# A hybrid decoder block on one core: x laid out feature by feature by the host instead of turned on the chip

## What was changed

The host also hands over `xT`, x feature by feature with the eight columns of `norm_mix` in front. It is loaded in five parts between the weight quarters and split straight from SBUF; the transposes are gone. The row sums come from a square over all of it on ScalarE, a sum over the eight feature tiles on VectorE, and two small matmuls with ones, which also serve for both token tiles at once. The token-major x, still needed for the residual, is loaded later, and the row scale is spread after the first section. Some declarations are left out below.

```diff
@@ -41,7 +41,8 @@
 MASKED = -3.0e38
 UNIT = 2048
 SLOTS = 4
-WARM_UPS = (7, 3)
+WARM_UPS = 9
+XT_PARTS = [(0, KT + SEQ), (KT + SEQ, KT + 2 * SEQ)] + [(KT + 2 * i * SEQ, KT + 2 * (i + 1) * SEQ) for i in range(1, 4)]
 QUARTERS = 12
 
 
@@ -108,7 +108,11 @@
         gflat = gates[:].rearrange("p a k t -> p (a k t)")
         qflat = qkv[:].rearrange("p s t d -> p (s t d)")
         sq_tmp = gflat[:, 0:1024].rearrange("p (t d) -> p t d", t=TT)
-        junk_x = qflat[:, 0:1024]
+        xT_cols = qflat[:, 2048 - KT:4096]
+        nm_first = xT_cols[:, 0:KT]
+        xT_feat = xT_cols[:, KT:KT + 2048].rearrange("p (k t) -> p k t", k=KT)
+        xT_sq = gflat[:, 2048:4096].rearrange("p (k t) -> p k t", k=KT)
+        x_sums = gflat[:, 1024:1024 + SEQ]
         xn_feat = qflat[:, 4096:6144].rearrange("p (k t) -> p k t", k=KT)
         u_feat = qflat[:, 0:2048].rearrange("p (k t) -> p k t", k=KT)
         conv_feat = qflat[:, 2048:4096].rearrange("p (k t) -> p k t", k=KT)
@@ -127,7 +131,7 @@
         zb = banks[0:4]
         qkT_ps, score_ps, probsT_ps, o_ps = banks[4:8]
         tb = banks[4:8]
-        r_ps = {"x": banks[3], "h": banks[7]}
+        r_ps = {"x": banks[5], "h": banks[7]}
         upb = banks[4:6]
 
 
@@ -198,13 +204,21 @@
             def load_quarter(q):
                 sp.dma_start(raw[:, q // 4, quarter(q)], stream[q // 4, :, quarter(q)]).then_inc(quarter_landed[q], 16)
 
-            load_x(0)
+            def load_xT(i):
+                a, b = XT_PARTS[i]
+                sp.dma_start(xT_cols[:, a:b], xT[:, a:b]).then_inc(xT_landed[i], 16)
+
+            load_xT(0)
+            load_quarter(0)
+            load_xT(1)
+            load_quarter(1)
+            for i in range(2, len(XT_PARTS)):
+                load_xT(i)
+                load_quarter(2 * i - 2)
+                load_quarter(2 * i - 1)
+            for q in range(KT, QUARTERS):
+                load_quarter(q)
             sp.dma_start(prm[:], params).then_inc(prm_landed, 16)
-            load_quarter(0)
-            load_quarter(1)
-            load_x(1)
-            for q in range(2, QUARTERS):
-                load_quarter(q)
             sp.dma_start(raw[:, 3, :], stream[3, :, :]).then_inc(raw_landed[3], 16)
 
             with sp.Fori(1, U_FFN // SLOTS) as i:
@@ -213,6 +227,8 @@
                     sp.dma_start(raw[:, s, :], unit_at(i * SLOTS + s)).then_inc(raw_landed[s], 16)
 
             sp.wait_ge(feat_taken, U_OUTB - U_C)
+            load_x(0)
+            load_x(1)
             sp.dma_start(g_ffn, norm_ffn.to_broadcast([P, D])).then_inc(gffn_landed, 16)
 
 
@@ -250,11 +266,8 @@
             pool.affine_select(out=mask_bf[:], in_=mask_bf[:], compare_op=ALU.is_ge, fill=MASKED, base=0,
                                pattern=[[-1, P]], channel_multiplier=1).then_inc(ident_ready, 1)
             pool.wait_ge(half_ready, 1)
-            for t in range(TT):
-                pool.wait_ge(x_squared, t + 1)
-                pool.tensor_scalar(sst[:, t:t + 1], ssx[:, t:t + 1], 1.0 / D, EPS, ALU.mult, ALU.add).then_inc(x_rms_step, 1)
-                pool.wait_ge(x_rms_step, t + 1)
-                pool.tensor_tensor(rx[:, t:t + 1], sst[:, t:t + 1], half[:, 0:1], ALU.pow).then_inc(x_rms, 1)
+            pool.wait_ge(x_rms_step, 1)
+            pool.tensor_tensor(rx[:], sst[:], half[:, 0:TT], ALU.pow).then_inc(x_rms, 1)
             pool.wait_ge(ssq_ready, 4)
             pool.tensor_scalar(rqk[:], ssq[:], 1.0 / P, EPS, ALU.mult, ALU.add).then_inc(qk_rms_step, 1)
             pool.wait_ge(qk_rms_step, 1)
@@ -294,25 +307,20 @@
 
             act.wait_ge(half_ready, 1)
             act.activation(mx[:, 0, :], half[:, 0:2], ACT.Copy)
-            act.wait_ge(prm_landed, 16)
-            quarter_hi_part(0)
-            for b in range(4):
-                act.wait_ge(x_turned, b + 1)
-                for k in (2 * b, 2 * b + 1):
-                    ins = act.activation(acts[:, 1, 0, k, :], tb[b][:, (k % 2) * SEQ:(k % 2 + 1) * SEQ], ACT.Copy,
-                                         scale=prm[:, PC_NM + k:PC_NM + k + 1])
-                ins.then_inc(xT_hi, 1)
-                quarter_hi_part(2 * b + 1)
-                if b < 3:
-                    quarter_hi_part(2 * b + 2)
-
-            for t in range(TT):
-                for c in range(2):
-                    act.wait_ge(x_landed[t][c], 16)
-                if t:
-                    act.wait_ge(x_squared, t)
-                act.activation(junk_x, x_tok[:, t, :], ACT.Square, accum_out=ssx[:, t:t + 1]).then_inc(x_squared, 1)
-            for q in range(KT, QUARTERS):
+
+            def xT_hi_part(i):
+                act.wait_ge(xT_landed[i], 16)
+                for k in (i,) if i < 2 else (2 * i - 2, 2 * i - 1):
+                    act.activation(acts[:, 1, 0, k, :], xT_feat[:, k, :], ACT.Copy,
+                                   scale=nm_first[:, k:k + 1]).then_inc(xT_hi, 1)
+
+            for i in range(len(XT_PARTS)):
+                xT_hi_part(i)
+                for q in (i,) if i < 2 else (2 * i - 2, 2 * i - 1):
+                    quarter_hi_part(q)
+            quarter_hi_part(KT)
+            act.activation(xT_sq, xT_feat, ACT.Square).then_inc(x_squared, 1)
+            for q in range(KT + 1, QUARTERS):
                 quarter_hi_part(q)
             split_hi(3, raw_landed, 16)
 
@@ -351,9 +359,10 @@
                 act.activation(qkT[:, u % 2, 1, :], qkT_ps[:, SEQ:2 * SEQ], ACT.Copy,
                                scale=prm[:, PC_KN:PC_KN + 1]).then_inc(qkT_ready, 1)
 
-            act.wait_ge(x_rms, TT)
-            with act.Fori(0, SEC_V) as i:
-                qkv_section(i, True)
+            act.wait_ge(x_rms, 1)
+            qkv_section(0, True)
+            act.wait_ge(xn_ready, 1)
+            qkv_section(1, True)
             qkv_section(SEC_V, False)
 
 
@@ -498,9 +507,9 @@
                                   w_hi[:, q // 4, quarter(q)].bitcast(F32), ALU.subtract).then_inc(
                                       lo_ready if q % 4 == 3 else quarter_lo, 1)
 
-            def broadcast_rms(r, rms):
-
-                dve.wait_ge(rms, TT)
+            def broadcast_rms(r, rms, count):
+
+                dve.wait_ge(rms, count)
                 for t in range(TT):
                     ins = dve.tensor_scalar(diag[:, t, :], ident[:], r[:, t:t + 1], None, ALU.mult)
                 ins.then_inc(diag_ready, 1)
@@ -510,31 +519,42 @@
                 dve.tensor_copy(r_row[:], r_ps[which][:, 0:SEQ]).then_inc(r_row_ready, 1)
                 dve.wait_ge(r_row_ready, count)
 
-            dve.wait_ge(prm_landed, 16)
-            dve.wait_ge(ident_ready, 3)
-
-            quarter_lo_part(0)
-            for b in range(4):
-                dve.wait_ge(xT_hi, b + 1)
-                for k in (2 * b, 2 * b + 1):
-                    dve.scalar_tensor_tensor(out=acts[:, 1, 1, k, :], in0=tb[b][:, (k % 2) * SEQ:(k % 2 + 1) * SEQ],
-                                             scalar=prm[:, PC_NM + k:PC_NM + k + 1], in1=acts[:, 1, 0, k, :].bitcast(F32),
+            def xT_lo_part(i):
+                for k in (i,) if i < 2 else (2 * i - 2, 2 * i - 1):
+                    dve.wait_ge(xT_hi, k + 1)
+                    dve.scalar_tensor_tensor(out=acts[:, 1, 1, k, :], in0=xT_feat[:, k, :], scalar=nm_first[:, k:k + 1],
+                                             in1=acts[:, 1, 0, k, :].bitcast(F32),
                                              op0=ALU.mult, op1=ALU.subtract).then_inc(xT_ready, 1)
-                quarter_lo_part(2 * b + 1)
-                if b < 3:
-                    quarter_lo_part(2 * b + 2)
-            broadcast_rms(rx, x_rms)
+
+            for i in range(len(XT_PARTS)):
+                xT_lo_part(i)
+                for q in (i,) if i < 2 else (2 * i - 2, 2 * i - 1):
+                    quarter_lo_part(q)
             for q in range(KT, QUARTERS):
                 quarter_lo_part(q)
-            take_r_row("x", 1)
+                if q == KT + 1:
+                    dve.wait_ge(x_squared, 1)
+                    dve.tensor_reduce(x_sums, xT_sq.rearrange("p k t -> p t k"), axis=AX_X, op=ALU.add).then_inc(x_summed, 1)
             split_lo(3, 4)
-            for k in range(KT):
-                ins = dve.scalar_tensor_tensor(out=xn_feat[:, k, :], in0=tb[k // 2][:, (k % 2) * SEQ:(k % 2 + 1) * SEQ],
-                                               scalar=prm[:, PC_NM + k:PC_NM + k + 1], in1=r_row[:], op0=ALU.mult, op1=ALU.mult)
-            ins.then_inc(xn_ready, 1)
+            dve.wait_ge(x_totalled, 1)
+            dve.tensor_scalar(sst[:], banks[4][:, 0:2 * TT].rearrange("p (t a) -> p t a", a=2)[:, :, 0], 1.0 / D, EPS,
+                              ALU.mult, ALU.add).then_inc(x_rms_step, 1)
+            dve.wait_ge(ident_ready, 3)
+            broadcast_rms(rx, x_rms, 1)
+
+            def normalize_x():
+
+                take_r_row("x", 1)
+                dve.wait_ge(prm_landed, 16)
+                for k in range(KT):
```

(43 more changed lines are left out.)

## The computation

```python
xn  = rmsnorm(x, norm_mix)                 # x * rsqrt(mean(x*x) + 1e-6) * norm_mix
z   = xn @ w_in                            # 1024 -> 8192: B_A, C_A, X_A, Q, K, V, G_A, G_B
a   = (B_A * causal_dwconv3(C_A * X_A)) @ w_out_a
b   = attention(rmsnorm(Q), rmsnorm(K), V) @ w_out_b      # 8 heads of 128, causal
h   = x + (sigmoid(G_A) * a + sigmoid(G_B) * b) @ w_o
out = h + (silu(g) * u) @ w_down,  [g | u] = causal_dwconv3(rmsnorm(h, norm_ffn) @ w_up) + bias
```

## Baseline

| | |
|---|---|
| measured time, median of 3 | 472.31 us |
| profiled execution, span | 470.4 us |
| PE (matmul) busy | 464.2 us, 99% |
| DVE busy | 325.0 us, 69% |
| ACT busy | 235.8 us, 50% |
| DMA, mean over the span | 178 GB/s |
| `x_tok` loads | 4 of 256 KB, 4.0 us to landing |
| quarter loads (`raw`) | 12 of 256 KB, 7.1 us to landing |
| `prm` load | 105 KB, 4.3 us to landing |

### Profiler output for the unedited kernel

One profiled execution on the slowest core, in us unless ns is written; L12 is line 12 of the kernel. 1 busy time (PEld: TensorE's weight loads), 2 busy tenths in 40 slices (PEclk: granted clock), 3 DMA queues, 4 the chain that ended last, 5 costly groups with the idle time before them and its releaser, 6 DMA issues.

```text
span 470.4 us, 8292 instructions
## 1 busy us (share of the span) xinstructions
PE 464.2 (99%) x3244; PEld 434.9 (92%) x3244; DVE 325.0 (69%) x439; ACT 235.8 (50%) x279; POOL 12.7 (3%) x24
## 2 busy tenths in 40 slices
PE   7999999999999999999999999999999999999997
PEld 7788888999999999999999889999999999999995
DVE  2895574767566579765567577987777777776773
ACT  3975564554555343344344337574544545555530
POOL 1100040000000000000000020000000000000000
PEclk9999999999999999999999999999999999999999
DMA  8979454343435445545564244365454545454102
GB/s 246 395 268 346 184 180 178 125 145 106 163 100 210 167 155 183 187 180 222 198 233 181 89 180 159 118 244 196 178 178 178 178 184 184 176 200 193 45 0 89
DMA packets 13843, 83.75 MB, mean 178 GB/s; under 512 B 1536, under 2 KB 1664, under 8 KB 4352
## 3 DMA queue, kind: packets, MB, share of 16 engines
q1 hardware_dynamic: 13824, 83.48, 48.8%
HBM read 82.42 MB, written 1.05 MB: 177 GB/s over the span
## 4 chain that ended last, share of the span: by engine, by line
PE 94%; ACT 2%; DVE 2%; DMA 1%; SPq 1%; issue 0%; POOL 0%; ACTq 0%
PE bank L784 30%; PE bank L786 30%; PE bank L785 30%; DMA raw<-stream 1%; PE bank L874 1%; PE bank L901 1%; PE bank L883 1%; ACT w_hi L292 1%; DVE qkv L777 1%; PE bank L893 1%; DVE w_lo L497 1%; PE bank L885 0%; ACT qkv L314 0%; ACT acts L302 0%; PE bank L946 0%; PE bank L902 0%
## 5 line engine op out<-in xcount | busy, mean ns | idle before, releaser
L784 PE MATMUL bank<-acts,w_hi 128*128 128x256 f32 (+1 forms) x800 | 228.1, 285 | 0.0
L786 PE MATMUL bank<-acts,w_lo 128*128 128x256 f32 (+1 forms) x800 | 226.3, 283 | 0.0
L785 PE MATMUL bank<-acts,w_hi 128*128 128x256 f32 (+1 forms) x800 | 226.3, 283 | 0.0
L489 DVE TENSOR_TENSOR w_lo<-raw,w_hi 128x2048 fp32r<-128x2048 f32 x74 | 169.4, 2291 | 58.8 <-ACT w_hi L279 58.5
L279 ACT ACTIVATE w_hi<-raw 128x2048 fp32r<-128x2048 f32 x74 | 141.5, 1917 | 110.3 <-PE bank L786 107.0
L784 PEld LDWEIGHTS bank<-acts,w_hi 128*128 128x128 f32 x800 | 153.4, 192 | 0.6 <-DVE acts L688 0.2
L785 PEld LDWEIGHTS bank<-acts,w_hi 128*128 128x128 f32 x800 | 153.4, 192 | 0.4
L786 PEld LDWEIGHTS bank<-acts,w_lo 128*128 128x128 f32 x800 | 153.3, 192 | 0.0
L784 PE MATMUL bank<-w_hi,acts 128*128 128x512 f32 x216 | 85.0, 393 | 1.8 <-DVE acts L520 1.4
L785 PE MATMUL bank<-w_lo,acts 128*128 128x512 f32 x216 | 84.2, 390 | 0.0
L786 PE MATMUL bank<-w_hi,acts 128*128 128x512 f32 x216 | 84.1, 390 | 0.0
(11 more groups left out here) (100 smaller groups left out, 250.4 us busy)
## 6 DMA issues: line engine op xcount, KB each, us to landing
raw<-stream SPq DMA_DIRECT2D x74, 1024.0 KB, 4.8
raw<-stream SPq DMA_DIRECT2D x12, 256.0 KB, 7.1
x_tok<-x SPq DMA_DIRECT2D x4, 256.0 KB, 4.0
out<-qkv SPq DMA_DIRECT2D x4, 256.0 KB, 2.1
qkv<-norm_ffn SPq DMA_DIRECT2D x1, 512.0 KB, 5.5
prm<-params SPq DMA_DIRECT2D x1, 105.0 KB, 4.3
```

The costliest lines, as they stand in the source:

```text
L489: dve.tensor_tensor(w_lo[:, slot, :], raw[:, slot, :], w_hi[:, slot, :].bitcast(F32), ALU.subtract).then_inc(lo_ready, 1)
L784: pe.matmul(out_, st(0), mv(0), start=start, stop=False)
L785: pe.matmul(out_, st(0), mv(1), start=False, stop=False)
L786: return pe.matmul(out_, st(1), mv(0), start=False, stop=stop)
```

## Measured

About level: a run takes 0.28% less time than it did.

| | before | after |
|---|---|---|
| median of 20 runs | 473.2 us (471.45 to 475.12) | 471.5 us (470.5 to 474.24) |
| profiled span | 470.4 us | 468.5 us |

The ratio is 0.9972 (0.996 to 0.9984), a gain of 1.3 us of 473.2; the two medians differ by 1.7 us. The two profiled executions differ by 1.9 us. Both are listed with the full granted clock, and that turns out to matter: many runs of the kernel before are not.

A forecast was written before the change was run, and what follows sets the result against it. TensorE, busy 99% of the span, was taken to bound the kernel. Gains of 2.4 and 1.0 less costs of 0.6 and 0.5 made 2.3 us, rounded up to 2.7: 469.6 us, range 467.6 to 472.0.

The forecast's parts named there:

- most weight lay on more than 0.5%: Whole kernel: faster by over 0.5% had chance 0.56, within 0.5% 0.39, slower by over 0.5% 0.05.
- the start comes about 2.9 us earlier, 2.4 us net of a late quarter: TensorE's first real matmul: from 8.70 to near 5.8 us, less 0.5 us for about the third weight quarter arriving late.
- the sums cost one wait of 0.6 us: ScalarE's square and VectorE's sum ahead of the remainders of quarters 10 and 11: a new wait, priced at 0.6 us.
- transposes, the wait for the row of scales, two small matmuls: net 1.0 us: On TensorE: second transposes (0.8 us) and scales wait (about 0.5 us) go, two tiny matmuls cost 0.3 us; net 1.0 gained.
- the clock costs the change 0.5 us: First real matmuls, started at 5.8 us, run slowly at TensorE's lower speed, partly hidden under late quarters; 0.5 us charged.
- The last rounding: Total gain: 2.3 us raised to 2.7 us because the late quarter and the slow matmuls overlap.

## Afterwards

### Why the prediction was right on direction and too large

The time, 471.5 us, lies in the predicted 467.6 to 472.0, but the gain was put at 2.7 us of 472.3 and came out at 1.3 us by the ratio (1.7 us between the medians of the first series, 1.4 us when it was measured again); most weight lay on more than 0.5% and it was under 0.3%. That the direction came out is partly luck: by the counts below, more than half of the gain comes from the clock, which the prediction had as a cost.

**The main cause.** The gain is small because new waits of TensorE take back much of the earlier start, in some executions nearly all of it. The first product came 2.6 us earlier (8.70 to 6.10 us) and another 1.2 us net of work and waits on TensorE went, but then it waited 1.73 us for later weight quarters in one trace of the change and 3.05 us in the other. More than half of that is for weight quarter 10 (of 0 to 11), whose remainder stands on VectorE behind the 3.87 us sum of the squared x over the feature tiles. Between runs listed with the full clock the change is only 0.5 us better (472.08 to 471.60 us; 471.96 to 471.64 us, 0.3 us, where the two were measured together). With nothing but this sum made shorter, the change took 470.58 us, another 1.06 us less.

The rest of what was measured is TensorE's clock: 34 of 50 runs of the kernel before had a mean granted clock of 0.996 or less and took 1.4 us more than the other 16 (473.45 and 472.08 us); of the change 2 of 32 had it. By these counts that is worth about 34/50 x 1.4 = 0.95 us less some 0.2 us. The old kernel with only three more warm-up matmuls had it in 2 of 12 runs and took 472.07 us against 473.46 us (ratio 0.998), while its runs with the full clock were no faster than the old kernel's (472.03 and 472.08 us). So the clock accounts for what that kernel gained; that it accounts for the rest of the change's gain is by the counts, and the intervals of the two ratios overlap, so the split of 1.3 us into its two parts is good to some tenths of a us only. Why the change loses the clock less often (a warm-up without a break, or an idle gap of 0.91 instead of 1.42 us behind it) was not separated, and no execution of the kernel before with the lower clock was profiled. Nor is the listed mean a full account: with three parts of x loaded ahead of the first weight quarter, the runs listed with the lower clock were the faster ones (471.81 and 472.80 us).

**Step: the start comes about 2.9 us earlier, 2.4 us net of a late quarter.** The start itself was nearly right: 6.10 us (predicted 5.8). That it would reach the end was not. With three parts of x loaded ahead of the first quarter and a longer warm-up TensorE began at 8.34 us, and the kernel still took 471.44 us. TensorE merely waits later: 0.78 us at the third weight quarter in one trace, 0.96 us at the second and third together in the other (priced 0.5), and more at quarter 10.

**Step: the sums cost one wait of 0.6 us.** This is the term that was mis-sized, and the step that failed. The sum was priced as twice a contiguous one of 1024 elements (1.21 us), 2.4 us; it took 3.87 us, 1.9 ns an element instead of 1.2; it reads eight values 256 elements apart for each result, which the contiguous one does not. The remainder of weight quarter 10 stands behind it on VectorE. The wait it opens cost 0.95 us in one trace and 2.09 us in the other, where a weight quarter landed late: the prediction took one landing time for all runs and did not see that this chain has no slack. With the sum as three contiguous adds (2.3 us) the wait went and the kernel took 470.58 us against 471.64 us.

The Trainium skill, page "Advanced Engine Details and Errata", section "SBUF Cachelines", says that accesses which hit a different 16-byte line each time are slower. These traces agree in direction: the strided sum took 1.6 times as long an element as the contiguous reduction. Which part of that is the stride and which the short groups of eight was not separated.

**Step: transposes, the wait for the row of scales, two small matmuls: net 1.0 us.** Right. The second group of transposes and the wait were 0.79 us and 0.52 us, and the new matmuls take 0.36 us; another 0.24 us between the second and third quarter's products went too. In the profiled pair the sum closes: 2.60 + 0.79 + 0.52 + 0.24 - 0.78 - 0.95 - 0.36 = 2.06 us, and the second section starts 1.97 us earlier. But that pair is a good run of the change against a run of the kernel before without the low clock. In the other trace of the change the second section starts at 32.41 us, 0.5 us earlier than before. The spans follow: 470.4 us before, 468.5 and 469.9 us after.

**Step: the clock costs the change 0.5 us.** Wrong in sign over all runs. It was read from one trace of the kernel before, in which the clock first rises at 7.12 us and stays full. In both traces of the change it rose at 5.60 and 5.75 us, so the first product ran at once at the higher of the two levels (2.4 GHz, matmuls 0.23 us apart), and it is the kernel before that lost the clock, in two runs of three. The cost that was feared does exist: with x in eight parts and the same warm-up, one execution ran its first nine matmuls 0.43 us apart. How often that happens to the change was not measured. (The later transposes were read as 0.13 us apart; by their rows, eight in 0.79 us, they are 0.10 us apart, which changes nothing in the sum.)

**The last rounding**, from the sum of 2.3 us up to 2.7 us, had no row behind it: that the slow matmuls overlap with the late quarter had already been allowed for in the 0.5 us. It made the error larger.

### What to carry to other kernels

An earlier start is worth only what the next resource allows: before counting it, follow the engine that splits the weights to the piece that TensorE needs fifteen microseconds later, and ask how much slack it has. A reduction that gathers distant values should be priced by its own access pattern; adding contiguous halves took 2.3 us here instead of 3.87. For effects of one microsecond near the start of a kernel, read the granted clock in the list of all runs and not only in the profiled one, and try a few more warm-up matmuls as an experiment of its own.

### What the runs showed of the hardware

- TensorE's clock can fall after the work has begun: with three parts of x loaded ahead of the first weight quarter, after an idle gap of 2.72 us, the first matmuls of a product started 0.23 us apart, and then for about 3 us 0.43 us apart, at a granted clock of 0.50 (the 1.2 GHz level) from 8.73 to 12.15 us. With six more warm-up matmuls ahead of a gap of 2.31 us none of ten runs is listed with a lower mean, against six of twelve.
- At the beginning of a program the granted clock reads 1.00 even when TensorE is slow. With x loaded in eight parts instead of five the first nine 512-column matmuls started 0.43 us apart (0.6 us at the start of a quarter's product), from 6.00 us on, in a stretch whose granted clock reads 1.00. The trace's record of the clock has its first entry, a rise, at 10.56 us, between matmuls at 10.35 and 10.68 us, where the spacing changes. So the entry is right, and the 1.00 ahead of the first entry says nothing; there the spacing of the matmuls is the reading to take. The Trainium skill, page "TensorE: Matmul & The Clock Gate", section "Seeing it yourself", warns that the clock's events in a trace have been seen to be unreliable; in this trace and in that with the fall at 8.73 us they fit the spacing.
- The moment at which the clock first rises differs between executions: by the traces' records it was 5.60 and 5.75 us in two of the change, 3.94 us in one of the change with the contiguous adds and 10.56 us in one of the change with x in eight parts, all with the same warm-up. The same eighteen rows of warm-up took 4.21 us in the first two and 3.67 us in the third. The Trainium skill, page "TensorE: Matmul & The Clock Gate", section "What's actually happening", calls this varying from run to run; these traces agree.
- A weight quarter that landed late held ScalarE for 1.05 us in one execution of the change and not in the other, and the spans differ by 1.4 us. In this pair the difference is thus the landing of an early transfer, where the chain behind it has no slack; it is likely a part of the spread between runs. What makes them land late was not found.
